# Inner closings of a two-layer diffusion backbone step: squares and gates taken from PSUM, first modulated rows kept in their bank, weight loads placed ahead of modulation loads

**Profile.** How to read it: one execution, slowest core, us unless ns; L and a number is a source line. 1 busy time by engine, 2 the same in 40 slices (tenths; PEclk the granted TensorE clock), 3 DMA queues, 4 the chain that set the end, 5 groups by cost and what they waited for, 6 DMA issues and landing times.

```text
span 1472.8 us, 19791 instructions
## 1 busy us (share of the span) xinstructions
PE 1411.0 (96%) x7958; PEld 1208.0 (82%) x7958; DVE 701.2 (48%) x1227; ACT 538.2 (37%) x900; POOL 572.2 (39%) x443
## 2 busy tenths in 40 slices
PE   5999999899999999999899999998999999999998
PEld 3876776699898898898677867787989989989986
DVE  4477854632435435435763578626322222222235
ACT  4376804622131131231451367537312312322222
POOL 1431404434253243343242568542542442442440
PEclk9999999999999999999999999999999999999999
DMA  9524254236333333343334200042343212212201
GB/s 348 155 89 143 87 172 143 75 118 137 101 115 114 115 115 115 101 129 114 129 127 152 85 1 1 2 136 65 115 129 100 86 58 86 87 58 86 87 29 72
DMA packets 95026, 153.76 MB, mean 104 GB/s; under 512 B 10764, under 2 KB 49368, under 8 KB 94936
## 3 DMA queue, kind: packets, MB, share of 16 engines
q1 hardware_dynamic: 82432, 145.76, 30.2%
q10 hardware_dynamic: 12504, 6.75, 1.8%
HBM read 149.58 MB, written 2.92 MB: 104 GB/s over the span
## 4 chain that ended last, share of the span: by engine, by line
PE 78%; DVE 6%; POOL 3%; ACT 3%; issue 2%; DMA 2%; DVEq 0%; ACTq 0%; POOLq 0%
PE PS L1568 23%; PE PS L1570 23%; PE PS L1569 23%; POOL WL L1152 2%; PE PS L1619 2%; PE PS L1866 1%; PE PS L1855 1%; DMA RAW<-in_w_ffn_in 1%; DVE X L1303 1%; PE PS L1834 1%; PE PS L1717 1%; PE PS L1835 1%; ACT WH L865 1%; DVE HL L1338 1%; DVE XCB L1299 1%
## 5 line engine op out<-in xcount | busy, mean ns | idle before, releaser
L1152 POOL TENSOR_TENSOR WL<-RAW,WH 128x512 fp32r<-128x512 f32 x340 | 465.6, 1403 | 713.5 <-ACT WH L865 696.1
L1568 PE MATMUL PS<-HH,WH 128*128 128x384 f32 (+1 forms) x1152 | 357.6, 310 | 7.8 <-DVE HL L1338 3.3
L1569 PE MATMUL PS<-HL,WH 128*128 128x384 f32 (+1 forms) x1152 | 355.7, 309 | 0.0
L1570 PE MATMUL PS<-HH,WL 128*128 128x384 f32 (+1 forms) x1152 | 355.7, 309 | 0.0
L865 ACT CAST WH<-RAW 128x1024 fp32r<-128x1024 f32 x170 | 169.2, 1047 | 446.2 <-PE PS L1570 330.9
L1568 PE MATMUL PS<-WH,AH 128*128 128x512 f32 x640 | 250.3, 391 | 0.4 <-DVE AL L1355 0.4
L1570 PE MATMUL PS<-WH,AL 128*128 128x512 f32 x640 | 249.5, 390 | 0.0
L1569 PE MATMUL PS<-WL,AH 128*128 128x512 f32 x640 | 249.3, 390 | 0.0
L1568 PEld LDWEIGHTS PS<-HH,WH 128*128 128x128 f32 x1152 | 218.6, 190 | 17.5 <-issue 10.7
L1569 PEld LDWEIGHTS PS<-HL,WH 128*128 128x128 f32 x1152 | 218.6, 190 | 0.6
L1570 PEld LDWEIGHTS PS<-HH,WL 128*128 128x128 f32 x1152 | 218.4, 190 | 0.0
(11 more groups left out here) (222 smaller groups left out, 1641.1 us busy)
## 6 DMA issues: line engine op xcount, KB each, us to landing
RAW<-in_w_mod SPq DMA_DIRECT2D x43, 1024.0 KB, 5.1
RAW<-in_w_ffn_in SPq DMA_DIRECT2D x32, 1024.0 KB, 5.5
RAW<-in_w_ffn_out SPq DMA_DIRECT2D x32, 1024.0 KB, 4.7
RAW<-in_w_in_even SPq DMA_DIRECT2D x7, 1024.0 KB, 5.2
RAW<-in_w_qkv SPq DMA_DIRECT2D x6, 1024.0 KB, 5.0
RAW<-in_w_out_even SPq DMA_DIRECT2D x4, 1024.0 KB, 4.9
GG<-gates ACTq DMA_DIRECT2D x16, 256.0 KB, 3.8
RAW<-in_w_out_odd SPq DMA_DIRECT2D x4, 1024.0 KB, 4.9
```

The lines of the kernel that those rows point to most:

```text
L1152: ins = nc.gpsimd.tensor_tensor(cut(ring_view(WL, ld, j)), cut(w_view(ld, b)), cut(ring_view(WH, ld, j)).bitcast(f32), ALU.subtract)
L1568: MM(out, wh, xh, start=first, stop=False)
L1569: MM(out, wh, xl, start=False, stop=False)
L1570: return MM(out, wl, xh, start=False, stop=last)
```

**Old kernel.**

- median of 3 runs: 1475.33 us (1475.29 to 1478.77)
- profiled execution, its time and its span: 1474.63 us, 1472.8 us
- TensorE busy (matmul, weight load): 1411.0 us (96%), 1208.0 us (82%)
- VectorE, ScalarE, GpSimd busy: 701.2 us, 538.2 us, 572.2 us
- mean granted clock of TensorE: 0.989 of full speed
- `cut` of one tile on ScalarE at 273.2 us: 1.5 us of modulation, two casts of 0.6 us each
- TensorE's turns, modulation read and first tail tiles in the first closing: 272.1, 274.8, 277.5 and 281.2 us

**Reference program.**

```python
for layer in range(DEPTH):
    mod = ada_params(c, w_mod[layer], b_mod[layer])          # 6 vectors of 1024: silu(c) @ w_mod + b_mod
    h = modulate(rmsnorm(x, norm_mix_pre[layer]), mod[0], mod[1])
    y = mixer(h) @ w_out
    x = x + mod[2] * rmsnorm(y, norm_mix_post[layer])
    h = modulate(rmsnorm(x, norm_ffn_pre[layer]), mod[3], mod[4])
    x = x + mod[5] * rmsnorm(jnp.square(jax.nn.relu(h @ w1)) @ w2, norm_ffn_post[layer])
```

**Change tried.**

- The closings of the mixers (ph 1, 3): ScalarE squares each half row straight from the PSUM bank, VectorE multiplies it by the gain on its way from PSUM to ACC; the full-width square and multiply are gone. Gates are fetched earlier.
- Tiles 0 to 2: the first four modulated row blocks stay in their PSUM bank and are split from there; the bank is free after the split.
- Loads of `tiles(2)` come before the modulation pair that follows the turns; the split of its two blocks is placed at `norm` of tile 4 and `cut` of tile 3. The first feed-forward column tile is computed between the turns of tiles 3 and 4.
- Feed-forward closing (ph 2): turns three tiles behind instead of two; `norm` (VectorE's part of `pre`) one tile later; the two modulations (1,4) move from the last chunk to behind groups 2 and 3 of the key and value projection; the first query blocks are split after the last turn.

The core of the diff:

```diff
         for part in parts:
             if (part == "post" and ph) or (part == "pre" and ph < 4):
                 step(part, ph=ph, t=t, yb=n["b"] - 1)
+                if part == "pre" and ph != 2:
+                    step("norm", ph=ph, t=t)
 
     def T_(ph, t, cut=True):
 
 
     def normed(ph, t):
 
-        if t > 1:
-            T_(ph, t - 2, cut=False)
+        behind = 3 if ph == 2 else 2
+        if t >= behind:
+            T_(ph, t - behind, cut=False)
         P_(ph, t, ("post",))
-        if t > 1:
+        if t >= behind:
             cut_()
         P_(ph, t, ("pre",))
+        if ph == 2 and t:
+            step("norm", ph=ph, t=t - 1)
 
     def gate_out(layer, c, half):
 
 
         step("gin", q=gate_no(layer, c, half), layer=layer, c=c, half=half)
 
-    def ffn(layer, fillers, late, ahead=None, vec=()):
+    def ffn(layer, fillers, ahead=None, vec=()):
 
         fill, vec = list(fillers), list(vec)
         ph = 1 if layer == 0 else 3
 
 
         ld = tiles(0, 0)
+        steps[-1]["only"] = (0,)
+        later = dict(steps[-1], only=(1,), split=[])
         T_(ph, TT - 2)
+        steps.append(later)
         T_(ph, TT - 1)
+        ahead_ld = load("acols", src=("w1", layer), col=2 * P)
         mod(*fill.pop(0))
         tiles(0, 1, ld)
-        tiles(2)
+        tiles(2, None, ahead_ld)
         for c in range(FC):
             if c + 1 < FC:
                 tiles(4 * c + 4)
...
                 if last:
                     if t in (0, 2, 4):
                         flush()
-                    if t in (1, 3) and late:
-                        mod(*late.pop(0))
                     if ph + 1 < 4:
                         normed(ph + 1, t)
                     else:
...
     for d in (0, 1):
         rg(3, d)
     step("gmlp", uses_a=4)
+    gate_out(0, 2, 0)
+    gate_out(0, 2, 1)
     step("ybh", tile=0)
     flush()
     for t in (0, 1):
     step("ybl", tile=0)
     step("yb", tile=2, of=gated)
     step("ybh", tile=2)
+    gate_in(0, 2, 0)
+    gate_in(0, 2, 1)
     step("ybl", tile=2)
     mod(*fill[3])
-    gate_out(0, 2, 0)
-    gate_out(0, 2, 1)
     for nb in (0, 1):
         j = bload(("w_out_even",), nb) if nb else j_out
         for t in range(TT):
...
                 step("ya", uses_m=1, t=t + 2)
             if nb == 0 and t in (1, 3):
                 mod(0, 4, t // 2)
-            if nb == 0 and t == 1:
-                gate_in(0, 2, 0)
-                gate_in(0, 2, 1)
             if nb == 0 and t in (0, 4):
                 flush()
             if nb:
                 normed(1, t)
-    j_kv = ffn(0, [(0, 5, 0), (0, 5, 1)], [(1, 4, 0), (1, 4, 1)], (("w_qkv",), 2),
+    j_kv = ffn(0, [(0, 5, 0), (0, 5, 1)], (("w_qkv",), 2),
                [(1, 0, 0), (1, 0, 1), (1, 1, 0), (1, 1, 1), (1, 3, 0), (1, 3, 1)])
     bhalf(("w_qkv",), 2, 1)
+    j_first = bhalf(("w_qkv",), 0, 0)
 
     step("l1in")
     units = [(g, t) for t in range(TT) for g in range(NKV)]
         step("kT", uses_m=1, t=t, group=group)
 
     for nb in (2, 0, 1):
-        j = j_kv if nb == 2 else bload(("w_qkv",), nb)
+        j = j_kv if nb == 2 else j_first if nb == 0 else bload(("w_qkv",), nb)
+        if nb == 0:
+            bhalf(("w_qkv",), 0, 1)
         for t in range(TT):
             bgroup("qkv", nb, t, j)
             group = n["b"] - 1
-            if nb == 2 and t < 2:
-                T_(2, TT - 2 + t)
-            if nb == 2 and t == 1:
+            if nb == 2 and t < 3:
+                T_(2, TT - 3 + t)
+            if nb == 2 and t == 0:
+                step("norm", ph=2, t=TT - 1)
+            if nb == 2 and t in (2, 3):
+                mod(1, 4, t - 2)
+            if nb == 2 and t == 4:
                 flush()
             if nb == 2 and t > 1:
                 keys_turned(t - 2, group - 2)
     for nb in (0, 1):
         j = bload(("w_out_odd",), nb) if nb else j0
         for t in range(2 - 2 * nb, TT):
+            if nb == 0 and t == 2:
+                gate_in(1, 2, 0)
+                gate_in(1, 2, 1)
             wout(nb, t, j)
-            if nb == 0 and t in (2, 3):
-                gate_in(1, 2, t - 2)
             if nb:
                 normed(3, t)
-    ffn(1, [(1, 5, 0), (1, 5, 1)], [])
+    ffn(1, [(1, 5, 0), (1, 5, 1)])
 
     mod_step = {ld: i for i, s in enumerate(steps) if s["kind"] == "mod" for ld in (s["ld"], s["ld"] + 1)}
...
     behind = {i: k for i, k in zip(groups, groups[1:]) if steps[i]["what"] == steps[k]["what"]}
     at = 0
     last_qkv = [i for i, s in enumerate(steps) if s["kind"] == "B" and s["what"] == "qkv"][-1]
+    last_turn = [i for i, s in enumerate(steps) if s["kind"] == "cut" and s["ph"] == 2][-1]
+    last_g2 = [i for i, s in enumerate(steps) if s["kind"] == "G2" and s["layer"] == 0][-1]
     last_values = [i for i, s in enumerate(steps) if s["kind"] == "PV"][-1]
     first_gates = next(i for i, s in enumerate(steps) if s["kind"] == "A" and s["what"] == "gate")
     last_inputs = [i for i, s in enumerate(steps) if s["kind"] == "rg"][-1]
         place = last_inputs if i == first_gates else behind.get(i, i) if rank > 1 else i
         if i == last_qkv and rank > 1:
             place = last_values
+        if i == last_g2 and rank > 1:
+            place = last_turn
+        if steps[i]["kind"] == "B" and steps[i]["what"] == "wout" and steps[i]["nb"] and rank < 2:
+            place = next(k for k in range(i, len(steps)) if steps[k]["kind"] == ("norm", "cut")[rank] and steps[k]["t"] == TT - 1 - rank)
         at = max([at, place] + [mod_step[ld] for ld in range(max(0, owner[j] - 9), owner[j] - 1) if ld in mod_step])
...
 
         def m_bank(u):
             return PS[:, 6 + u % 2, :]
+
+        def in_bank(s):
+
+            return s["t"] < 3
+
+        def first_rows_of(s):
+
+            if in_bank(s):
+                return m_bank(s["tm"]).rearrange("p (k n) -> p k n", k=4)
+            return HF[:, 0:4, :]
 
         def modc(layer, c):
             return MODC[:, layer, {0: 0, 1: 1, 3: 2, 4: 3}[c], :, :]
...
                                               A[name][0, d].rearrange("(j o) i n -> o i j n", o=2)[odd]).then_inc(const_in[7], 16)
                 elif k == "post":
                     ph, t = s["ph"], s["t"]
+                    if ph % 2:
+                        nc.scalar.activation(STAT[:, t, 1:2], STAT[:, t, 0:1], ACT.Sqrt, scale=1.0 / D, bias=YSQ[:, t, 1:2])\
+                            .then_inc(ysum, 1)
+                        continue
                     b = s["yb"]
                     act.wait_ge(b_free[b % 2], b // 2 + 1)
                     if ph == 2 and t == 0:
...
                     cols = slice(t * P, t * P + P)
-                    upto(act, m_free, u - 1)
-                    nc.scalar.copy(HH[:, 0:4, cols], HF[:, 0:4, :]).then_inc(h_hi, 1)
+                    if in_bank(s):
+                        act.wait_ge(h_mod, 3 * (ph - 1) + t + 1)
+                    else:
...
                         nc.scalar.activation(V[:, s["t"], :], bank, ACT.Gelu_apprx_tanh).then_inc(b_free[b % 2], 1)
                         act.wait_ge(b_free[b % 2], b // 2 + 1)
                         link(nc.scalar.activation(U[:, s["t"], :], V[:, s["t"], :], ACT.Square, accum_out=SV[:, s["t"], 0:1]))
-                    elif s["what"] == "wout" and s["nb"]:
+                    elif s["what"] == "wout":
+                        t, nb = s["t"], s["nb"]
                         act.wait_ge(b_ready[b % 2], b // 2 + 1)
-                        nc.scalar.copy(ACC[:, s["t"], 512:1024], bank).then_inc(b_free[b % 2], 1)
+                        dst = STAT[:, t, 0:1] if nb else YSQ[:, t, 0:1]
+                        scratch = PART[:, :] if s["ph"] == 3 and nb == 0 else junk(1)[:, 0:512]
+                        nc.scalar.activation(scratch, bank, ACT.Square, accum_out=dst).then_inc(y_squared, 1)
+                        act.wait_ge(y_squared, TT * (s["ph"] - 1) + TT * nb + t + 1)
+                        if nb == 0:
+                            link(nc.scalar.activation(YSQ[:, t, 1:2], YSQ[:, t, 0:1], ACT.Identity, scale=1.0 / D, bias=EPSC[:, :]))
                     elif s["what"] == "u":
                         act.wait_ge(b_ready[b % 2], b // 2 + 1)
                         nc.scalar.activation(U[:, s["t"], :], bank, ACT.Gelu_apprx_tanh).then_inc(b_free[b % 2], 1)
...
-                        dve.wait_ge(x_new, nchain - 1)
-                    if t == 0:
-                        for half in (0, 1):
-                            dve.wait_ge(gg_in[half], 32 * ph)
-                    gain = GG[:, (0 if ph in (1, 3) else 2) + (t > 0), :]
-                    V_.tensor_tensor(YG, ACC[:, t, :], gain, ALU.mult).then_inc(yg_ready, 1)
+                    y = ACC[:, t, :]
+                    if ph % 2 == 0:
+                        if nchain > 1:
+                            dve.wait_ge(x_new, nchain - 1)
+                        if t == 0:
+                            for half in (0, 1):
```

(70 more changed lines are left out.)

**Predicted.** TensorE, the matrix engine, was taken to set the time, so its idle time counts. 1475 + 4 (mixer closings) + 10 (feed-forward closing) = 1489 us, between 1474 and 1496.

**Outcome.** Change in run time: +1.1%.

The changed kernel takes 1492.3 us (median of four, 1491.0 to 1495.6) against 1475.56 us (median of four too): the ratio is 1.0112 with a 95% interval of 1.0093 to 1.013, so 16.7 us more, between 14 and 19. The profiled execution is the slowest of the four (1495.6 us, span 1493.8 us), so the traces lie 21.0 us apart. What is read from this pair of traces is therefore a few us too large in all.

What follows compares the result with a forecast made beforehand.

Steps and rivals of the forecast that it cites:

- Direction and mechanism: All three closings: the modulation's second half waits for a RAW slot until a later-placed split; slower, chance 0.79.
- The chain behind the last turn: Feed-forward closing: 3 us of cut, a cast, four subtractions at 1.4 and 5.1 of load, about 14 us, hardly hidden.
- the cast of a weight block: Feed-forward closing: a cast counted within the about 14 us before the modulation's second half is loaded.
- The chain in a mixer closing: From cut(3): about 3 us of cut, cast 1.0, two subtractions of 1.4, load 5.1; about 12 us, some 5 hidden.
- The waits that follow: Mixer closings: 7 to 8 us idle at the modulation, plus 1 to 2 for the kept bank.
- A subtraction made twice: Mixer closings: new waits were set in place of 6 to 7 us idle, then less a 1.3 us bank wait.
- a bank wait of 1.3 us that ends: Mixer closings: TensorE's 1.3 us wait for a bank ends, entered as a gain.
- the 2 us that were entered: Net loss forecast for each mixer closing: about 2 us worse, 4 together.
- The term of 3 us for a following gap and the lower clock: Feed-forward closing, behind the modulation wait: a gap of some 2 us and a lower clock add 3 us.
- 7 of old idle time: Feed-forward closing: 7.0 us of TensorE idle time in the kernel before, set against the new waits; about 10 worse.
- The sum: Whole kernel: 1475 + 4 for the mixer closings + 10 for the feed-forward closing = 1489 us.
- The rival: Turns come early enough that TensorE does not wait for modulation loads: two thirds of 20 us gained, about 1462; faster 0.13.

**Why the prediction was right, and where it was too small.**

The main cause of the 16.7 us is that in each closing a load for the modulation starts late. The buffer RAW has two slots, a load waits for the split of the block two places before it, and the change moved just these splits to the end of the closing (in the mixer closings by placing the weights of tiles(2) ahead of the modulation in the order of loads as well), while TensorE meets the modulation directly behind the last turns. TensorE waits for these loads 6.4, 12.7 and 6.5 us. Splitting the first query blocks early again gave back 9.4 us; loading the modulation pair ahead of the tiles(2) weights gave back 12.1 us; both together gave 18.9 us and a kernel of 1473.4 us, which is 0.24% under the kernel before (0.1 to 0.4%).

- **Direction and mechanism.** It was forecast that the second half of the modulation would wait for the split two loads before it, in all three closings. The trace shows this, with the load started 0.02 us after the last subtraction. Either of two edits cures each place: in the mixer closings an earlier split (8.0 us back) or another order of loads (12.1 us), in the feed-forward closing an earlier split (9.4 us) or another order of loads (8.9 us). So it is the slot, and neither the order nor the place by itself.
- **The chain behind the last turn** of the feed-forward closing was put at 14 us. Measured from the end of the turn (761.14 us) to the first matmul with the late half (775.96) it is 14.8 us: 2.7 of cut, 1.3 and 4.9 of GpSimd, 5.9 of load. TensorE waits 12.7 + 1.1 us of it. The sum fits better than its terms: the cast of a weight block that the forecast counted is not in the chain, GpSimd's share of the cut (1.3 us) is there in its place.
- **The chain in a mixer closing** was put at 12 us from the cut of tile 3, with a cast and one block's split. Measured in the first closing it begins at the cast of the first block and takes 13.1 us to the end of the load (270.82 to 283.91), as GpSimd splits both blocks in it, with the low part of tile 3 between them. The waits that follow were sized well: 6.4 + 1.4 us at the modulation (7 to 8 forecast) and 2.1 at the kept bank (1 to 2).
- **A subtraction made twice, in the mixer closings.** From these waits the forecast took 6 to 7 us of idle time of the kernel before, and then a bank wait of 1.3 us that ends. That wait was already among the idle time. Moreover its own terms give 0 to 3 us, about 1 in the middle, and not the 2 us that were entered. Without the second subtraction the trace's own waits give 9.9 - 6.3 = 3.6 us, and the changed kernel's trace shows 3.56 and 3.59; in two other traces with the same order of steps in the first and third closing it is 2.4 and 4.1, 1.9 and 2.3.
- **The term of 3 us for a following gap and the lower clock, in the feed-forward closing,** was on the small side. That stage lost 13.3 us in the trace of the changed kernel, where 10 were forecast. Waits grew from 8.1 to 17.9 us, so of the 13.3 us about 3.5 are left for the lower clock: an estimate, by subtraction. A wait of 2.8 us for the low part of the key and value weights stands in front of the last turns and not behind them. But this trace is of the slowest of the four executions, and with the same order of steps in this stage, in kernels that changed only the mixer closings, two other executions lost 10.1 and 14.2 us. Less the 7 us that the rest of the forecast gives for this stage (14 of chain less 7 of old idle time), the term is 3 to 7 us in these three executions. The lowest is the one whose clock stayed full at the front.
- **The sum** was 1489 us, 14 us more than before, and 1492.3 was measured. The rival, that the turns come early enough for the loads not to matter, would have given about 1462 us. With both load waits removed the kernel takes 1473.4, so even then only 2 to 3 of the 13 us that it hoped for exist.
- **What of the rest?** Each mixer closing is 1 to 4 us shorter than before once the loads are in time. In the first closing, by the trace with the modulation pair loaded first, this is the clock: TensorE idled 6.0 us of 35 against 5.9 before, at a mean granted clock of 1.00 against 0.90. Which part of the change does it (the squares and gates taken from PSUM, or the tile computed between the turns) was not tried. With no bank kept the kernel took 1471.8 us, not told apart from 1473.4.
- **What stays lost in the feed-forward closing** is about 4 us in every variant without the load wait (535.1 to 535.8 against 531.1 us). The traces put most of it down to the lower clock. With the query weights loaded behind the modulations, TensorE idles 3.9 us from 734 to 770, as before (3.8), but its clock is 0.91 in the mean and not 1.00, which is about 3 us of 36 (an estimate). The clock fell at the front of this closing, close behind the wait of 2.8 us for the key and value weights, in six traces; in the seventh, with the modulation pair loaded first, the same wait left it full. The first matmul behind it takes 0.79 us in the changed kernel and 0.51 us in that variant:

```profile
744.56 0.79 PE L1639 MATMUL PS<-WH,HH 128*128 128x512 f32 x1 [2.79 <-POOL WL L1199]
...
737.29 0.51 PE L1638 MATMUL PS<-WH,HH 128*128 128x512 f32 x1 [2.79 <-POOL WL L1198]
```

No kernel removed this wait, so its price is read from traces and not shown by an experiment. Nor was it tried which edit brings it: the turns one tile later, or the modulations that moved out of the last chunk of the feed-forward.

The Trainium skill ("TensorE: Matmul & The Clock Gate", section "Part 1: The HAM clock gate") gives two levels of the clock, 1.2 GHz for an idle array and 2.4 GHz for a busy one. The trace agrees: the granted clock is 0.50 behind the gaps of 6.4 and 12.7 us, and eight modulation matmuls take 1.93 us there against 1.06.

**What to carry to other kernels.**

With few buffers between load and use, the place of the step that empties a buffer decides when the load two places further on starts. Before such a step is moved later, look up which load waits for that slot, and where the first engine meets its data. An idle stretch can cost more than its length, since the first matmuls behind it may run at the lower clock: behind the waits of 6.4 and 12.7 us they did, behind the one of 2.8 us in six traces of seven.

Two ways free a slot in time, an earlier split or another order of loads. They differ in who pays: the early split lengthened GpSimd's run and brought back 3.2 us of another wait, the other order brought back 2.3 us where the postponed weights were needed.

**What the runs showed of the hardware.**

GpSimd and VectorE slow each other. In the timeline of GpSimd after the change, four half-block subtractions take 6.99 us while VectorE works on rows of SBUF, and 4.92 us when it is idle:

```profile
737.51 6.99 POOL L1199 TENSOR_TENSOR WL<-RAW,WH 128x512 fp32r<-128x512 f32 x4 [1.57 <-ACT WH L899]
...
765.08 4.92 POOL L1199 TENSOR_TENSOR WL<-RAW,WH 128x512 fp32r<-128x512 f32 x4
```

VectorE pays as well. The same gain multiply (1,024 columns) of the kernel before takes 1.22 us in the first closing with GpSimd idle, and 2.18 us in the feed-forward closing, in the middle of GpSimd's four blocks:

```profile
255.50 1.22 DVE L1299 TENSOR_TENSOR XCB<-ACC,GG 128x1024 f32<-128x1024 f32 x1
...
746.27 2.18 DVE L1299 TENSOR_TENSOR XCB<-ACC,GG 128x1024 f32<-128x1024 f32 x1
```

The Trainium skill ("GPSIMD Engine Reference", section "Key points") says that GpSimd shares its SBUF interfaces with VectorE and contends with its instructions that have two SBUF inputs; this multiply has two, and both traces agree. This makes a split inside a closing dearer: 1.75 us per half block, where its row on the profile's page has a mean of 1.38 and an idle VectorE leaves it at 1.23 us. These prices are read from rows as they stand; no run was made to isolate them.
